# An encoder layer with a mixture of experts: where the experts' norm weights are multiplied in, which engine scales the rows, and how many search rounds run early

## What was changed

The rows h are now stored without the weights `g_ffn`: ScalarE scales the residual by the inverse root alone, behind the exponential of the same tile (for the last tile, behind the copy of the affinities), where VectorE had scaled and multiplied right after the inverse root. `experts` keeps `g_ffn` in two free slots of the buffer of the final norm and VectorE multiplies it into the gathered rows, 1024 columns and 512 columns per expert: before the first expert, and at chunk 8 of each expert for the next one. The load of `g_final` moves behind the loop. Thirteen rounds of the search run in `mix` before the last tile is in, not eleven, so that two of the last eight rounds are over the prompt's 256 columns and not over 512.

```diff
--- before.py
+++ after.py
@@ -1024,7 +1024,7 @@
 
 
 S_ROUNDS, P_ROUNDS = S_CAP // 8, P_CAP // 8
-EARLY_ROUNDS = {S_TILES + 1: (1, 1, 1), S_TILES + 2: (1, 1, 1), S_TILES + 3: (1, 1, 1), S_TILES + 4: (1, 1, 0)}
+EARLY_ROUNDS = {S_TILES + 1: (1, 1, 1), S_TILES + 2: (1, 2, 1), S_TILES + 3: (1, 2, 1), S_TILES + 4: (1, 1, 0)}
 
 
 EARLY = sum(sum(n) for n in EARLY_ROUNDS.values())
@@ -1075,7 +1075,6 @@
         parts = sb("mx_parts", [P, P])
         gain_out, ident, eps = shared.gain_out, shared.ident, shared.eps
         gain_router = sb("mx_gain_router", [P, DT])
-        gain_ffn = sb("mx_gain_ffn", [P, D])
         o, x, x2, h, merged = lead.o, lead.x, lead.x2, lead.h, lead.merged
         m_hi = [lead.m_hi, sb("mx_m_hi", [P, DT, P], F32R)]
         m_lo = [lead.m_lo, sb("mx_m_lo", [P, DT, P], F32R)]
@@ -1135,7 +1134,6 @@
             lead.store(sp, d, blocks[-1], len(blocks) - 1)
             for t in range(2):
                 sp.dma_start(x[t], d["x_tiles"][t]).then_inc(x_in[t], 16)
-            sp.dma_start(gain_ffn[:], d["g_ffn"]).then_inc(late_in, 16)
             sp.dma_start(w_router[:], d["w_router"]).then_inc(late_in, 16)
             sp.dma_start(gain_router[:], d["g_router"]).then_inc(late_in, 16)
             sp.dma_start(gather_parts[:], d["gather_parts"]).then_inc(late_in, 16)
@@ -1182,6 +1180,12 @@
             def take_root2():
                 act.wait_ge(squared, squares)
                 act.activation(rt2[:], ss2[:], ACT.Sqrt, bias=eps[:], scale=1.0 / D).then_inc(root2, 1)
+
+            def scale_h(t):
+                if t >= 2:
+                    act.wait_ge(h_out[t % 2], 16 * (t // 2))
+                act.wait_ge(refined, REFINE * (t + 2 + min(t + 1, TILES - 2)))
+                act.activation(h[t % 2], x2[t % 2], ACT.Copy, scale=rs2[:]).then_inc(normed2, 1)
 
             def copy_ht(t):
                 for k in range(2):
@@ -1250,6 +1254,8 @@
                     act.wait_ge(topped, 2 * (t + 1))
                     act.activation(e_aff[:], bank[6][:, LOGITS], ACT.Exp, bias=neg_top[:], scale=rs2[:],
                                    accum_out=e_sum[:]).then_inc(exped, 1)
+                    if t < LAST:
+                        scale_h(t)
                 if 0 <= t:
                     act.wait_ge(aff_turned, t + 1)
                     seg, col = (divmod(t * P, S_SEG) if t < S_TILES else divmod((t - S_TILES) * P, P_SEG))
@@ -1257,6 +1263,8 @@
                     first = 0 if t < S_TILES else EARLY % 2
                     act.activation(route.rows[row:row + EXPERTS, first, col:col + P], bank[7][0:EXPERTS, 0:P],
                                    ACT.Copy).then_inc(rowed, 1)
+                    if t == LAST:
+                        scale_h(t)
 
         @block.vector
         def _(dve):
@@ -1282,12 +1290,6 @@
                     dve.wait_ge(hi_m, 2 * n + k + 1)
                     dve.tensor_tensor(m_lo[n % 2][:, :, ROW_HALF[k]], by_block(bank[k]),
                                       m_hi[n % 2][:, :, ROW_HALF[k]].bitcast(F32), ALU.subtract).then_inc(lo_m, 1)
-
-            def scale_h(t):
-                if t >= 2:
-                    dve.wait_ge(h_out[t % 2], 16 * (t // 2))
-                dve.scalar_tensor_tensor(out=h[t % 2], in0=x2[t % 2], scalar=rs2[:],
-                                         in1=gain_ffn[:], op0=ALU.mult, op1=ALU.mult).then_inc(normed2, 1)
 
             def add_a(t):
 
@@ -1331,7 +1333,7 @@
                 else:
                     add_x(t)
                 if t == 0:
-                    dve.wait_ge(late_in, 64)
+                    dve.wait_ge(late_in, 48)
                     dve.tensor_tensor(w_router[:], w_router[:],
                                       gain_router[:].unsqueeze(2).broadcast_to([P, DT, ROUTER_COLS]),
                                       ALU.mult).then_inc(router_scaled, 1)
@@ -1345,11 +1347,12 @@
                     search(s, 1)
                 if 0 <= t:
                     dve.wait_ge(root2, t + 1)
+                    if t:
+                        dve.wait_ge(normed2, t)
                     inverse_root(dve, refined, refines, ss2[:], rt2[:], [tmp2[:, i, :] for i in range(3)],
                                  rs2[:], 1.0 / D)
                     refines += REFINE
                     if t < LAST:
-                        scale_h(t)
                         search(s, 1)
                         if n < TILES:
                             lower(n)
@@ -1366,8 +1369,6 @@
                     if t >= 2:
                         dve.wait_ge(aff_turned, t - 1)
                     dve.tensor_scalar(aff[:, t % 2, :], e_aff[:], e_inv[:], None, ALU.mult).then_inc(aff_made, 1)
-                    if t == LAST:
-                        scale_h(t)
                 search(s, 2)
             dve.wait_ge(rowed, TILES)
             for r in range(EARLY, EARLY + CLOSING):
@@ -1650,6 +1651,8 @@
         gained, measured = sem("fi_gained"), sem("fi_measured")
         rooted = sem("fi_rooted")
         last_out = sem("fi_last_out")
+        ROWS_GAINED = 2 * EXPERTS
+        gain_s, gain_p = fin[:, FIN_SLOTS - 1, :], fin[:, FIN_SLOTS - 2, 0:WIDE]
         block = ctx.enter_context(nc.Block())
         FILLS, TURNS = 3, 4
         COPIES, FIRST_COPIES = 6, 0
@@ -1668,7 +1671,10 @@
 
         @block.sync
         def _(sp):
-            sp.dma_start(gain[:], d["g_final"]).then_inc(const_in, 16)
+            sp.dma_start(gain_s, d["g_ffn"]).then_inc(const_in, 16)
+            for i in range(2):
+                sp.dma_start(gain_p[i * P_CAP:(i + 1) * P_CAP, :],
+                             d["g_ffn"][0:P_CAP, i * WIDE:(i + 1) * WIDE]).then_inc(const_in, 16)
 
             def load_w(e, c):
                 sp.wait_ge(lo_w, e * W_CHUNKS + c + 1)
@@ -1678,6 +1684,8 @@
                 sp.dma_start(w[:, c % SLOTS, :], d["w_experts"][e, c]).then_inc(w_in[c % SLOTS], 16)
 
             def load_fin(t):
+                if t == FIN_SLOTS - 2:
+                    sp.wait_ge(gained, ROWS_GAINED)
                 if t >= FIN_SLOTS:
                     sp.wait_ge(fin_moved[t % FIN_SLOTS], stored_at(t - FIN_SLOTS))
                 sp.dma_start(fin[:, t % FIN_SLOTS, :], d["acc_tiles"][t]).then_inc(fin_moved[t % FIN_SLOTS], 16)
@@ -1689,6 +1697,7 @@
             with sp.Fori(0, LAST) as e:
                 for c in range(W_CHUNKS):
                     load_w(e, c)
+            sp.dma_start(gain[:], d["g_final"]).then_inc(const_in, 16)
             for c in range(W_CHUNKS):
                 load_w(LAST, c)
                 if c == FIN_LOAD:
@@ -1766,7 +1775,7 @@
             pool.wait_ge(rows_in, 32)
             for i in FIN_LAST:
                 pool.wait_ge(fin_moved[i], stored_at(i))
-            pool.wait_ge(const_in, 16)
+            pool.wait_ge(const_in, 64)
             for k in range(HALVES):
                 c = slice(k * WIDE, (k + 1) * WIDE)
                 pool.wait_ge(added_p, k + 1)
@@ -1853,7 +1862,7 @@
                         lower_last(1)
                         square_last(1, 1)
                         root_last(1)
-                        act.wait_ge(gained, 3)
+                        act.wait_ge(gained, ROWS_GAINED + 3)
                         act.wait_ge(refined, (len(FIN_ROOTS) + 1) * REFINE)
                         act.activation(last_p, last_p, ACT.Copy, scale=last_rs[0:P_CAP, 1:2]).then_inc(rooted_p, 1)
                     elif last and c == W_CHUNKS:
@@ -1932,10 +1941,18 @@
                 dve.wait_ge(hi_x, fills + i + 1)
                 dve.tensor_tensor(lo, src, hi.bitcast(F32), ALU.subtract).then_inc(lo_x, 1)
 
+            def gain_rows(gathers):
+                dve.wait_ge(gathered_s, gathers)
+                dve.tensor_tensor(x_s[:], x_s[:], gain_s, ALU.mult).then_inc(gained, 1)
+                dve.wait_ge(gathered_p, gathers)
+                dve.tensor_tensor(x_p[:, 0:WIDE], x_p[:, 0:WIDE], gain_p, ALU.mult).then_inc(gained, 1)
+
             dve.sem_inc(lo_w, SLOTS)
             choose(dve, route, ch)
             dve.wait_ge(ch.prepared, 3)
             split(0, 0)
+            dve.wait_ge(const_in, 48)
+            gain_rows(16)
             for i in range(FILLS):
                 low_x(0, i)
             for c in range(1, AHEAD):
@@ -1969,11 +1986,11 @@
                         invert_last(1)
                     elif last and c == W_CHUNKS:
                         add_s(1)
-                        dve.wait_ge(gained, 3)
+                        dve.wait_ge(gained, ROWS_GAINED + 3)
                         dve.wait_ge(added_s, HALVES)
                         dve.tensor_tensor(last_s[:, WIDE:D], y_s[:, WIDE:D], gain[:, WIDE:D], ALU.mult).then_inc(gained, 1)
                         invert_last(0)
-                        dve.wait_ge(gained, 2 * HALVES)
+                        dve.wait_ge(gained, ROWS_GAINED + 2 * HALVES)
                         dve.tensor_scalar(last_s, last_s, last_rs[:, 0:1], None, ALU.mult).then_inc(rooted, 1)
                     elif c in DOWN_STEP:
```

(8 more changed lines are left out.)

## What the kernel has to compute

```python
def _rmsnorm(x, g):
    y = x * rsqrt(mean(x * x, axis=-1) + 1e-6)
    return y * g

def _expert_choice_ffn(h, w_router, w_gate, w_up, w_down):      # h is (N, 1024), 16 experts, 2048 wide
    cap = 2 * N // 16                                           # 128 rows and 64 rows per expert
    aff = softmax(h @ w_router, axis=-1)
    gate, idx = top_k(aff.T, cap)                               # each expert takes its best tokens
    xe = h[idx]
    hid = silu(einsum('ecd,edf->ecf', xe, w_gate)) * einsum('ecd,edf->ecf', xe, w_up)
    ye = einsum('ecf,efd->ecd', hid, w_down) * gate[..., None]
    return zeros_like(h).at[idx].add(ye)

x = x + mixers(rmsnorm(x, g_attn), ...)
h = rmsnorm(x, g_ffn)
y = rmsnorm(x + _expert_choice_ffn(h, ...), g_final)            # each group routed as its own set
```

## The kernel as it stood

| what | value |
|---|---|
| time, median of 3 runs | 2470.87 us (2470.27 to 2471.0) |
| time of the profiled execution | 2470.5 us |
| its span | 2468.7 us |
| TensorE busy (matmul) | 2417.9 us, 98% |
| VectorE busy | 1672.4 us, 68% |
| ScalarE busy | 1453.1 us, 59% |
| mean granted TensorE clock | 0.992 |
| chain that ended last, TensorE's share | 69% |

### One profiled run, no edit

The page is one execution under the profiler, slowest core; times in us unless marked ns, Lnnn a source line. Parts: engine busy times, 40 slices in busy tenths (PEclk is TensorE's granted clock), DMA queues, the critical chain, the costliest instruction groups (busy, mean ns, idle before and its releaser), DMA issues.

```text
span 2468.7 us, 43415 instructions
## 1 busy us (share of the span) xinstructions
PE 2417.9 (98%) x16386; PEld 2180.5 (88%) x16386; DVE 1672.4 (68%) x2432; ACT 1453.1 (59%) x2050; POOL 166.2 (7%) x172
## 2 busy tenths in 40 slices
PE   9999999999699999999999999999999999999997
PEld 7888878777498989999998989999998989999896
DVE  6354389854876767676676767666676767667677
ACT  4332189977555655556565655556565555556574
POOL 0000000000010110101010110101010110101010
PEclk9999999999899999999999999999999999999999
DMA  7353256554476767767676776767676776767696
GB/s 252 121 178 111 68 164 215 163 171 141 153 262 224 261 229 252 248 235 250 223 261 224 258 236 244 251 233 253 222 261 224 256 247 237 253 221 262 224 327 221
DMA packets 104551, 545.30 MB, mean 221 GB/s; under 512 B 11344, under 2 KB 19920, under 8 KB 54800
## 3 DMA queue, kind: packets, MB, share of 16 engines
q1 hardware_dynamic: 97072, 518.19, 59.6%
q0 software_dynamic: 7392, 25.96, 4.5%
HBM read 503.21 MB, written 40.89 MB: 220 GB/s over the span
## 4 chain that ended last, share of the span: by engine, by line
PE 69%; DVE 1%; DMA 1%; ACT 1%; issue 0%; POOL 0%; SPq 0%; DVEq 0%; ACTq 0%
PE ex_gate_ps L2091 16%; PE ex_up_ps L2091 16%; PE ex_gate_ps L2093 7%; PE ex_up_ps L2093 7%; PE ex_down_ps L2106 2%; PE ex_down_ps L2110 2%; PE ex_down_ps L2107 2%; PE ex_down_ps L2108 2%; PE ex_down_ps L2111 2%; PE ex_up_ps L2107 2%; PE ex_up_ps L2111 2%; PE ex_up_ps L2108 2%; PE ex_up_ps L2106 2%; PE ex_up_ps L2110 2%; DMA fi_x<-acc_scratch 1%
## 5 line engine op out<-in xcount | busy, mean ns | idle before, releaser
L1927 DVE TENSOR_TENSOR ex_w_lo<-ex_w,ex_w_hi 128x2048 fp32r<-128x2048 f32 x384 | 879.8, 2292 | 440.2 <-ACT ex_w_hi L1823 436.8
L1823 ACT ACTIVATE ex_w_hi<-ex_w 128x2048 fp32r<-128x2048 f32 x384 | 733.3, 1910 | 208.7 <-PE ex_down_ps L2111 106.8
L2091 PE MATMUL ex_gate_ps<-ex_xt,ex_w_hi 128*128 128x384 f32 x2048 | 591.8, 359 | 0.9 <-DVE ex_xt L1933 0.9
L2091 PE MATMUL ex_up_ps<-ex_xt,ex_w_hi 128*128 128x384 f32 x2048 | 592.1, 359 | 0.0
L2093 PE MATMUL ex_up_ps<-ex_xt,ex_w_lo 128*128 128x192 f32 x2048 | 512.7, 250 | 0.0
L2093 PE MATMUL ex_gate_ps<-ex_xt,ex_w_lo 128*128 128x192 f32 x2048 | 512.7, 250 | 0.0
L2093 PEld LDWEIGHTS ex_gate_ps<-ex_xt,ex_w_lo 128*128 128x128 f32 x2048 | 391.1, 191 | 0.6
L2093 PEld LDWEIGHTS ex_up_ps<-ex_xt,ex_w_lo 128*128 128x128 f32 x2048 | 391.2, 191 | 0.0
L2091 PEld LDWEIGHTS ex_gate_ps<-ex_xt,ex_w_hi 128*128 128x128 f32 x2048 | 384.5, 188 | 1.8 <-issue 1.2
L2091 PEld LDWEIGHTS ex_up_ps<-ex_xt,ex_w_hi 128*128 128x128 f32 x2048 | 384.5, 188 | 0.0
L1845 ACT ACTIVATE ex_up_low<-ex_up_ps 128x384 f32<-128x384 f32 x128 | 62.9, 491 | 207.9 <-PE ex_up_ps L2093 207.9
(11 more groups left out here) (310 smaller groups left out, 4001.2 us busy)
## 6 DMA issues: line engine op xcount, KB each, us to landing
ex_w<-in_w_experts SPq DMA_DIRECT2D x384, 1024.0 KB, 4.8
pj_w<-in_w_in SPq DMA_DIRECT2D x54, 512.0 KB, 3.7
pj_xr<-in_xt SPq DMA_DIRECT2D x12, 512.0 KB, 6.1
o_scratch<-ld_out SPq DMA_DIRECT2D x24, 256.0 KB, 5.4
at_bias<-in_near_bias SPq DMA_DIRECT2D x4, 1536.0 KB, 8.8
q_p<-in_x SPq DMA_DIRECT2D x12, 512.0 KB, 4.4
acc_scratch<-k_p SPq DMA_DIRECT2D x12, 512.0 KB, 5.3
h_scratch<-q_p SPq DMA_DIRECT2D x12, 512.0 KB, 2.9
```

Source lines behind the costliest of these rows:

```text
L1823: act.activation(w_hi[:, c % SLOTS, :], w[:, c % SLOTS, :], ACT.Copy).then_inc(hi_w, 1)
L1927: dve.tensor_tensor(w_lo[:, c % SLOTS, :], w[:, c % SLOTS, :], w_hi[:, c % SLOTS, :].bitcast(F32), ALU.subtract).then_inc(lo_w, 1)
L2091: nc.tensor.matmul(out[:, b, 0:2 * CAP], w_hi[:, slot, f], xt[:, k, :, :].rearrange("p h c -> p (h c)"), start=k == 0, stop=False)
```

## Timing with the edit

Slower: a run takes 2.7% more time than it did.

The changed kernel takes 2534.96 us, median of 5 runs (2532.66 to 2540.7), beside 2470.27 us for the kernel before (5 runs): ratio 1.0267, 95% interval 1.0255 to 1.0279, so 64.7 us slower. The profiled execution, the fastest of the five, has a span of 2530.6 us against 2468.7, 61.9 more.

The account below looks back on a forecast made before the run. TensorE was taken to bound the token-tile stages and to be busy without a break among the experts. The terms 2470.9 + 39.6 + 18 + 1, rounded down for the clock term, gave 2527 us, range 2507 to 2545.

Parts of the forecast that it names:

- the load is late by 5.0 us: Token-tile stages: merged-input load waits behind the store of h; squares begin 5.0 us later, 4.4 lost in nine stages, 39.6 us.
- the idle time drops the clock: Token-tile stages: TensorE idles about 4 us, then runs at a lower clock; about 2 us more a stage, 18 us.
- the rest: Search rounds -1.6 us, multiplying first gathered rows +1.6, extra constant load delaying first weights up to 1; loop work fits idle VectorE.
- The strongest way to the other side: Token-tile stages: load lands before ScalarE needs it, nothing lost, narrower rounds leave 2469.5 us; faster 0.02, same 0.05.

## Afterwards

### Why the prediction was right, and where a term was off

The main cause of the measured outcome is the order of SyncE's queue. The change computes the scaled rows h behind the exponential, SyncE waits for them to store them, and the load of the merged input of the tile three on, next in the same queue, goes out 1.4 us behind the end of the exponential where it had gone out 3.7 us ahead of it. It then paces the stage: nine stages take 20.5 us each on average where it took 13.65. With the load put ahead of the store of h, and nothing else altered, the kernel took 2474.3 us, where the changed kernel took 2535.0 and the kernel before 2468.3 to 2470.3.

- **Forecast: the load is late by 5.0 us, of which TensorE feels 4.4; nine stages, 39.6 us.** Right. ScalarE waited for nine loads, 46.3 us in total (5.1 each), and TensorE waited 42.1 us for the normalised rows made from them, 1.6 of it in a stage where it had waited 1.6 before: 40.5 us, 4.5 each. Moving VectorE's own scaling to that late place, in the kernel before, took 2539.5 us, so it is the lateness and not ScalarE's additional 1.14 us a stage.
- **Forecast: the idle time drops the clock, about 2 us a stage, 18 us; called the least certain.** Right in mechanism, and a little small in size. It was read from one place of the kernel before, where TensorE had stood idle for 2.26 us and the clock was 0.52 behind it. In the changed kernel the granted clock was 0.50 (1.2 GHz) for 4.3 us of work after the idle time, and in that stage the stretch from the normalised rows to the exponential grew from 6.22 to 8.34 us; over all nine it grew by 19.7 us. With matmuls put in to keep TensorE busy, this stretch was back at 6.23 us in seven stages, and the kernel took 2520.8 us. Each measured against runs of the kernel before made beside it, that gives back 12.2 us and not 19, as one stage lost its clock all the same, the added matmuls cost 1.9 us in a stage with little to fill, and in its profile 3.7 us were lost ahead of the first of them. In the low stretch the multiplications over 512 columns start 0.43 us apart, at full clock 0.23. The Trainium skill, "TensorE: Matmul & The Clock Gate", section "Back-to-back issue gap", gives columns over 1.2 GHz for the low clock, which makes an estimate of 427 ns for 512 columns; the trace agrees. Its section "HAM oscillation — how this bites in real kernels" tells of a kernel that waits for a load in every tile and starts every tile at the low clock; the trace agrees, as all nine stages here start at 0.50.
- **Forecast: the rest, about +1 us (-1.6 for two narrower search rounds, +1.6 for multiplying the first gathered rows, up to 1 for an extra constant load).** Right in sign and size in the profile: the turn to the experts grew by 0.67 us and the loop over the experts by 0.05. The rounds gave 1.6 back, the multiplication put TensorE's first transposition 1.65 later behind the gather, and ScalarE's lists, behind the first weights, were 1.0 us late. What the forecast missed: VectorE, freed of the last tile's scaling, starts the search 0.3 us sooner; and a second search round stands ahead of the affinities in one stage, for which TensorE waited 1.2 us once the load was on time. In the changed kernel most of this is hidden, as TensorE's own work is slow there: that stage's stretch was 8.7 us, where the other eight took 8.1 to 8.5.
- **Sum.** The forecast's terms add up to 58.6, which is 2529.5 us; it was rounded down to 2527, away from the 2535.0 that were measured. In the profiled executions `mix` began 0.5 us earlier after the change, so that 62.4 us have to be placed behind its start. They are 40.5 for the wait, 19.7 for the clock, 0.7 for the turn to the experts and the loop, and about 1.4 for transposes: the two groups of a stage, which overlapped (the second started 0.55 us after the first), now stand apart (0.71), nine times. That makes 62.3. The 58.6 is short of it by the transposes, for which it had no term, by 1.7 in the clock and by 0.9 in the wait. The median lies 2.3 us above the profiled execution, and no profile shows that part.

The strongest way to the other side was that the load lands in time, which was to leave 2469.5 us (2470.9 less 1.6 is 2469.3, and it left out the 1.6 us of the multiplication). It needed the load issued by about 622 in a stage whose squares begin at 626.6, and the issue was bound to the end of the exponential at 625.5 by the order of the queue.

Open: with the load ahead of the store the kernel is still 0.26% above the one before (interval 0.15% to 0.36%), some 6 us. Its profiled execution, the fastest of the eight, shows about 2: from the start of `mix` to the first expert's multiplication 203.3 us against 201.6, and 0.5 in the loop. More was lost than that: the turn to the experts takes 29.0 us against 26.9, since ScalarE's lists come 2.4 us behind VectorE's and the first rows are multiplied, and one stage has the 1.2 us wait for the affinities. It is made up for by the first stage, which took 6.2 us at a granted clock of 1.00 from the normalised rows to the exponential where it had taken 7.8 at 0.78. Of the other executions the two slowest (2478.4 and 2479.2 us) had a mean granted clock of 0.989, the three fastest 0.992 and 0.993; whether the clock of this or other stages makes that difference was not seen.

The Trainium skill, "Perfetto Trace Analysis", section "DMA Instruction — HWDGE (DVE, Sync)", draws the wait for the semaphore on the issuing sequencer, ahead of the making of descriptors. The trace agrees: behind the wait for h neither the store nor the load appears before h is done, and both go out within 0.4 us then.

### What to carry to other kernels

Before a producer is moved later, look at who waits for it and at what stands behind that wait in the same in-order queue: nobody reads h before the experts' stage, but the load behind its store is read in the next stage. A load that closes a loop from one stage to the next can cost its whole time to landing in every stage as soon as it is issued at the end of one: here ScalarE waited 5.1 us for each, with a median of 4.9 us from issue to landing. Count the idle time of TensorE twice: here each 4.5 us of waiting brought 2.2 us of slower work after it.

### What the runs showed that was not expected

Keeping TensorE busy for 3.67 us of a wait is no guarantee for the clock: with 1.58 to 1.67 us idle behind the added matmuls, two stages went on at 1.00 and another fell, to 0.84 over a stretch of 7 us. The first stage shows the same without added matmuls: TensorE waits 1.6 us for its rows in four kernels, and the work behind it ran at 0.78 in the kernel before and in the changed one, and at 1.00 with the load moved ahead of the store and with VectorE's own scaling moved late.

And a constant load ahead of the first expert's weights can reach TensorE by way of ScalarE, whose lists of the sample group stand behind the split of those weights. With three constant loads (768 KB in total) and not one, the first weights are issued 1.9 us behind the first issue of the experts' stage where it was 0.7, and ScalarE's lists come 1.0 us behind VectorE's in the changed kernel and 2.4 with the load moved ahead. As the weights also took longer to land (5.7 and 7.1 us against 5.3), and no run left the constant loads out, their share of it is not shown.
